# Products that nobody reads in the waits of TensorE, first layer of a two-layer trunk

### What does this kernel compute?

```python
for i in range(DEPTH):
    h = rms_norm(x, ln_mix[i])
    if i % 2 == 0:
        proj = h @ a_w_in[j]
        tok = gmlp_spatial_gating(proj[..., :2 * TOK_WIDTH], a_ln_g[j], a_ln_b[j], a_w_s[j], a_b_s[j])
        xq = proj[..., 2 * TOK_WIDTH:]
    ...
    cross = memory_cross_attention(xq, mem, ln_mem[i], w_mem_kv[i], xq_norm[i], xk_norm[i])
    x = x + jnp.concatenate([tok, cross], axis=-1) @ w_out
    h = rms_norm(x, ln_mlp[i])
    x = x + jnp.square(jax.nn.relu(h @ w_up[i])) @ w_down[i]
```

### What was edited?

TensorE gets nine products that write a bank which is free at that time, and whose next real product (with `start=True`) overwrites what they wrote. Three of 163 columns stand ahead of the wait for `x`; one of 512 columns behind the first transposes of x, one behind those of xa, two ahead of the wait for the memory keys, one ahead of the wait for the values, and one ahead of the first output projection. All have float32 operands. For the last three places the bank's turn is now also waited for earlier.

```diff
+            def keep_busy(name, src, n):
+
+                for _ in range(n):
+                    pe.matmul(bank(name), ident, src, start=True, stop=True)
+
             pe.wait_ge(ones_set, 1)
             pe.wait_ge(tabs_in, 16)
+            for _ in range(3):
+                pe.matmul(bank("A0")[:, 0:N_TABS // 2], ident, tabs[:, 0:N_TABS // 2], start=True, stop=True)
             pe.wait_ge(x_in, 16)
             for i in range(4):
                 transpose_x(f"XT0_{i}", x, 2 * i, 2)
+            keep_busy("A0", x[:, 0:N], 1)
...
                         for half in range(2):
                             transpose_x(f"XA_{half}", xa, 4 * half, 4, CHUNK)
+                        keep_busy("A0", x[:, 0:N], 1)
...
+            open_turn("KT0_0")
+            keep_busy("KT0_0", x[:, 0:N], 2)
             keys_by_features(0, km, 2)
             end(project3(xg_hi, xg_lo, gate, names("P3", 1), False, True), "P3")
 
+            o = open_turn("SV_0")
+            keep_busy("SV_0", x[:, 0:N], 1)
             pe.wait_ge(v_ready, 1)
             pe.wait_ge(ws_in, 32)
...
+            open_turn("XO")
+            keep_busy("XO", x[:, 0:N], 1)
             project_heads(0)
             gated_by_features(1)
             pe.wait_ge(probs_ready, 1)
```

### Where does the old version spend its time?

One profiled execution on the slowest core, in us unless ns is written; L12 is line 12 of the kernel. 1 busy time (PEld: TensorE's weight loads), 2 busy tenths in 40 slices (PEclk: granted clock), 3 DMA queues, 4 the chain that ended last, 5 costly groups with the idle time before them and its releaser, 6 DMA issues.

```text
span 309.1 us, 3452 instructions; the slowest of 8 cores (302.4 to 309.1 us)
## 1 busy us (share of the span) xinstructions
PE 285.5 (92%) x1255; PEld 182.8 (59%) x1255; DVE 172.0 (56%) x278; ACT 156.4 (51%) x246; POOL 1.5 (0%) x7
## 2 busy tenths in 40 slices
PE   2789998699999999999999999988989999999973
PEld 2578867568778888888888844875333333333210
DVE  0599999867899999997899413273111000000001
ACT  2599963945788888889987232573110000000000
POOL 0000000000000000001000000000000000000000
PEclk9979999956999999999999999998788888888867
DMA  7999999958989999999999999999999999999961
GB/s 179 341 350 332 345 312 342 339 210 228 312 277 297 292 329 344 345 344 345 347 331 330 338 351 320 349 340 342 346 347 346 336 347 335 342 312 334 287 235 34
DMA packets 16080, 96.66 MB, mean 313 GB/s; under 512 B 1920, under 2 KB 2432, under 8 KB 5824
## 3 DMA queue, kind: packets, MB, share of 16 engines
q1 hardware_dynamic: 16064, 96.45, 93.6%
HBM read 96.18 MB, written 0.26 MB: 312 GB/s over the span
## 4 chain that ended last, share of the span: by engine, by line
PE 71%; DVE 16%; DMA 9%; issue 1%; ACT 1%; SPq 0%; DVEq 0%
PE bank L1272 22%; PE bank L1236 12%; PE bank L1238 11%; PE bank L1237 11%; DMA w_raw_late<-in_W 7%; DVE w_lo L521 6%; PE bank L1535 3%; DMA w_raw<-in_W 2%; PE bank L1509 2%; PE bank L1467 1%; PE bank L1410 1%; DVE hid_lo L885 1%; PE bank L1400 1%; PE bank L1655 1%; PE bank L1399 1%
## 5 line engine op out<-in xcount | busy, mean ns | idle before, releaser
L521 DVE TENSOR_TENSOR w_lo<-w_raw,w_hi 128x1024 fp32r<-128x1024 f32 (+1 forms) x92 | 105.8, 1194 | 4.6 <-ACT w_hi L623 4.3
L623 ACT ACTIVATE w_hi<-w_raw 128x1024 fp32r<-128x1024 f32 (+1 forms) x92 | 92.6, 1039 | 10.4 <-PE bank L1238 8.7
L1236 PE MATMUL bank<-w_hi,xg_hi 128*128 128x512 f32 (+1 forms) x96 | 38.9, 405 | 1.5 <-DVE w_lo L521 1.2
L1236 PE MATMUL bank<-w_hi,hid_hi 128*128 128x512 f32 x96 | 39.2, 408 | 0.0
L1238 PE MATMUL bank<-w_lo,hid_hi 128*128 128x512 f32 x96 | 38.4, 400 | 0.0
L1237 PE MATMUL bank<-w_hi,hid_lo 128*128 128x512 f32 x96 | 38.4, 400 | 0.0
L1237 PE MATMUL bank<-w_hi,xg_lo 128*128 128x512 f32 (+1 forms) x96 | 37.7, 392 | 0.0
L1238 PE MATMUL bank<-w_lo,xg_hi 128*128 128x512 f32 (+1 forms) x96 | 37.6, 391 | 0.0
L1272 PE MATMUL bank<-w_raw,xg 128*64 128x512 f32 x104 | 26.9, 670 | 0.0
L1236 PEld LDWEIGHTS bank<-w_hi,xg_hi 128*128 128x128 f32 x96 | 18.8, 195 | 6.4 <-DVE w_lo L521 2.8
L1201 DVE SCALAR_TENSOR_TENSOR x<-bank,small,x 128x256 f32<-128x256 f32 x2 | 0.9, 480 | 37.5 <-PE bank L1272 37.5
(11 more groups left out here) (214 smaller groups left out, 295.9 us busy)
## 6 DMA issues: line engine op xcount, KB each, us to landing
w_raw<-in_W SPq DMA_DIRECT2D x65, 1024.0 KB, 14.8
w_raw_late<-in_W SPq DMA_DIRECT2D x14, 1024.0 KB, 22.6
w_raw<-in_W SPq DMA_DIRECT2D x8, 512.0 KB, 28.8
w_raw_late<-in_W SPq DMA_DIRECT2D x6, 512.0 KB, 20.8
w_raw<-in_W SPq DMA_DIRECT2D x2, 768.0 KB, 14.3
w_raw<-in_W SPq DMA_DIRECT2D x4, 256.0 KB, 6.9
memT<-in_memT_d SPq DMA_DIRECT2D x1, 1024.0 KB, 15.6
w_raw<-in_rows_d SPq DMA_DIRECT2D x1, 768.0 KB, 26.9
```

The lines of the kernel that those rows point to most:

```text
L521: eng.tensor_tensor(part(w_lo, h % SPLIT, name), part(w_raw, raw_slot(h), name), part(w_hi, h % SPLIT, name).bitcast(F32), ALU.subtract).t ...
L623: act.activation(part(w_hi, h % SPLIT, name), part(w_raw, raw_slot(h), name), ACT.Copy).then_inc(w_hi_done, 1)
L1236: pe.matmul(o, hi, wh, start=start, stop=False)
```

### How long did it take before?

| what | value |
|---|---|
| median of 3 runs | 312.1 us (311.78 to 312.49) |
| the profiled execution | 311.24 us, span of its slowest core (core 1) 309.1 us |
| busy, core 1 | TensorE 92%, VectorE 56%, ScalarE 51% |
| DMA | 96.66 MB, mean 313 GB/s |

### Faster or slower?

Change in run time: -0.87%.

The changed kernel took 309.03 us (307.77 to 309.57, 6 runs), and the kernel before 311.76 us (311.26 to 312.49, 6 runs) beside it. The ratio is 0.9913 with a 95% interval of 0.9889 to 0.9936, so 2.7 us less.

What follows compares the result with a forecast made beforehand. It took the early path to run through VectorE, with TensorE on it where VectorE waits for a transposed tile. The start's 1.0 to 1.5 us and the mixer's 0.5 to 1, about 2.2, gave 309.9 us, range 307.6 to 312.0.

Steps and rivals of the forecast that it cites:

- The mechanism in the mixer: Behind the mixer's gaps of 2.14 and 1.21 us the clock is 0.54 from 60 to 75 us, costing 3.7 us.
- Its size: Mixer gain: 1.1 us on the slowest core until cores 0, 2 and 3 set the end; for them 0.5 to 1.
- The term at the start: First twelve products, from 9.05 us, at 0.23 instead of 0.43 us each: up to 2.4 us, counted as 1 to 1.5.
- a head start carries to the end: Time gained early stays, as DMA queues are mostly full: cores 4 and 5 differ by 2.2 us early, 2.8 in span.
- The other side: Fillers outlast gaps on cores without low clock and extra work lowers the tail's clock: 1 us more, 313.1 us; slower given 0.09.

Runs made afterwards that it cites:

- the first comparison: The whole change with all nine products against the kernel before, six runs each: 309.03 against 311.76 us, ratio 0.9913 (0.9889 to 0.9936).

### Why was the prediction right, and where it was not?

**The main cause.** In the kernel before, TensorE's clock falls to half (1.2 GHz) in the first layer's mixer, on some cores for 10 to 14 us, and four of the nine added products, those in the mixer's waits, end that. TensorE has two gaps there, of 2.14 and 1.21 us, with products of at most 256 columns between and just behind them. On a core where the clock stays low so long, the steps from some 16 to 85 us (from the first product with the packed operand to the transposes behind the first output projection) take 67 to 69.5 us instead of 64.6: 4.1 us more on three cores of the kernel before, up to 4.9 in its variants. TensorE then holds up VectorE and the loads of the weights: from 60 to 75 us of core 1 VectorE was busy for 10.11 us before and 13.94 after, and the DMA share was 0.71 and 0.97. In three profiled executions without the work in the mixer (the kernel before, the one with the products at the start alone, the one with nine products of one column) this happened on 3, 4 and 5 of 8 cores. In three with it (the whole change twice, the mixer's four alone) it happened on 0 of 24. More executions say the same by the mean clock of each core, which such a fall lowers by 0.02: 0.94 to 0.98 stood on 79 of 156 cores of the kernel before on one chip and on 41 of 64 on another, and on 1 of 48, 2 of 20 and 2 of 24 in the three sets with the four products. With those four alone the kernel took 0.993 of the time before (0.9887 to 0.9972, from three executions); with the five at the start alone 1.0015 (0.9971 to 1.0059); with all nine cut to one column 1.0022 (0.9986 to 1.0057).

The Trainium skill, on the page "TensorE: Matmul & The Clock Gate", section "What's actually happening", says that the array runs at half rate by default and that activity releases it. The runs agree: with all nine products in the same order and one column each, 5 cores of 8 took more than 67 us; with those of the change, none.

**The mechanism in the mixer: right.** The prediction built on the half clock behind the two gaps (0.54 from 60 to 75 us on core 1) and counted a gain for its end. It was 1.00 after, on all cores. It put the cost at 3.7 us by two cores that start alike (spans of 302.4 and 306.1 us); over the steps named above these two took 65.18 and 68.70 us, so 3.5.

**Its size: too small.** The prediction gave the mixer 0.5 to 1 us, because in the one execution at hand the cores that kept their clock took 308.0 us against 309.1, so that they would soon set the end. For that execution this holds: core 2, which had not lost time there, sets the end after, at 307.1 instead of 308.0 us. But the time is the slowest of eight cores in each run, and which core falls changes from run to run: in each of 29 executions of the kernel before at least three cores had a mean clock of 0.94 to 0.98, where a fall of 14 us puts it. So the slowest core may have the cost in it in nearly every execution, and the 1.1 us of a single one was too low a bound. The four products alone brought 0.7% of some 315 us, 2.2 us (0.9 to 3.6 by the interval).

**The term at the start: the step that failed.** The prediction counted 1 to 1.5 us for the first twelve products at 0.23 instead of 0.43 us each. Two things were wrong in it. Not all twelve were slow on that core: ten have rows of 0.63 us or more, the last two of 0.40, so full pace could save 2.0 us at most and not 2.4. And the tenth of them could not come much sooner, because the fourth piece of the weights was not there. The rows of the kernel before show it, on ScalarE, VectorE and TensorE of core 1:

```profile
11.78 0.63 ACT L623 ACTIVATE w_hi<-w_raw 128x512 fp32r<-128x512 f32 x1 [0.71 <-DMA w_raw<-in_W]
12.45 0.69 DVE L521 TENSOR_TENSOR w_lo<-w_raw,w_hi 128x512 fp32r<-128x512 f32 x1 [0.65 <-ACT w_hi L623]
13.19 0.63 PE L1236 MATMUL bank<-w_hi,xg_hi 128*128 128x512 f32 x1
13.66 0.40 PE L1237 MATMUL bank<-w_hi,xg_lo 128*128 128x512 f32 x1
```

The piece's `w_lo` ends at 13.14 us, and the tenth product begins at 13.19. In the changed kernel the products did run at 0.23, and then TensorE waited 0.93 us ahead of the tenth. On core 1 the transposes behind them came 0.63 us earlier, at 13.59 instead of 14.22. On the mean of eight cores the step behind them (the first product with the packed operand) came 0.3 us earlier than in the kernel before; in the experiments it came 0.4 to 0.5 us earlier on one chip and 0.9 us on the other than in kernels without the work at the start, in one profiled execution each. The kernel with the start alone took 1.0015 of the time (0.9971 to 1.0059), so 0.9 us less at the very most. The total, 309.9 us forecast and 309.03 measured, thus comes from one term too large and one too small: that it is so near is in part luck. Its two terms add up to 1.5 to 2.5 us, of which it took 2.2.

**That a head start carries to the end: right in part.** Every core needed 93.3 us from some 85 us to the second layer. But in the last 125 us it can be lost: core 2 took 126.6 us for them with TensorE at 0.81 before and 126.5 us at full clock after, and waited 13.8 us for weights then, where it had waited 1.9. The prediction had read the rule off two cores whose spans differ by 2.8 us; they came out of the mixer 1.9 us apart, and the other 0.9 arose in the last part. The latest core came out of the mixer 4.35 us earlier (83.73 instead of 88.08 us), and the kernel gained 2.7. That this difference is due to the stream of weights was argued from the waits and not tested. Nor is it known what the clock at the end had in it: four cores ran the last part at 0.81 in the profile before, none in the one after. On another chip the gain stands without that clock: in executions with no core's mean clock below 0.94 the four products in the mixer alone took 312.53 to 313.74 us (three executions), and the kernel before 313.56 to 316.92 (18).

**The other side, that the products outlast the gaps:** they did not. 0.42 and 0.34 us of the gaps were left, and with the product at no wait (1.13 us) as well the steps from 16 to 85 us took 64.62 to 64.80 us, where the best cores before took 64.63. Nor did the extra work bring the clock of the last part lower: in the six executions of the changed kernel in the first comparison no core's mean clock was below 0.978.

### What carries over to other kernels?

Where TensorE waits a few times within some microseconds and does small products in between, look at its granted clock behind that stretch on every core and in more than one execution. Idle filled with work that nobody reads cost nothing here where the step behind it still waited for another engine, and it took 4 us off the cores whose clock had stayed low. Look for the place whose fall lasts, and not for the largest gap: the pair in the gap of 2.14 us alone brought nothing (ratio 1.0006). Before counting on a faster stretch, look at what the engines that feed it wait for: at the start the pieces of the weights arrived no faster, and TensorE waited 0.93 us longer.

### What did the runs show of the hardware that was not expected?

- The clock fell in two ways in the same kernel. On some cores it was half for some 3 us and cost nothing (core 2 before had a clock of 0.50 from 58 to 60 us and took 64.63 us for the steps from 16 to 85 us). On others it stayed at half for 10 to 14 us, while TensorE showed no idle time at all (14.00 of 14 us busy at 0.52, with the pair ahead of the keys alone). That a stretch without gaps leaves the clock low was not explained by any run.
- The clock can stand at 0.81 on two cores of a die, with the other two at 1.00 (cores 0 and 1 of one execution of the changed kernel beside cores 2 and 3, from 220 us). The same page of the Trainium skill, in "Seeing it yourself", tells of a peak-current limiter that takes the whole die to 13/16 of the clock once three of its cores run dense products. 13/16 is the level of this case, but the two cores beside it at 1.00 show that it did not take the whole die; the measurement decides. In the first profile of the kernel before all four cores of the die had it.
- At 0.81 the last part's weight stream was as fast in that execution (331 against 333 GB/s from 220 to 290 us), and TensorE filled its waits: 67.83 instead of 56.97 us busy of 70.
